# A decoder step on one core: key transposes issued half a turn ahead in the merged run, rings of six and seven buffers, and three smaller edits

## The chip, the cores and the metric

The kernel runs on one core of one Trainium2 chip. The metric is the device time of one execution in microseconds (us). Before the change three runs gave 1215.03, 1215.15 and 1216.07, a median of 1215.15.

## What is computed

One inference step of one decoder layer over 544 tokens: 512 of a new prompt, and 8 x 4 tokens that extend 8 cached sequences of 2048 rows each. Everything is float32.

```python
x = x + 0.5 * swiglu(rmsnorm(x, norm_ffn1[l]), ffn1_w_in[l], ffn1_w_out[l])
m, k, v, lf, s_fin = token_mix(rmsnorm(x, norm_mix[l]), w_in_mix[l], fox_f_bias[l], lbs[l], ...)
x = x + m
x = x + 0.5 * swiglu(rmsnorm(x, norm_ffn2[l]), ffn2_w_in[l], ffn2_w_out[l])
return rmsnorm(x, norm_final), ...

def token_mix(...):
    p = h @ w_in
    o_a, s_fin = hgrn2(a_q, a_f, a_i, a_g, lb, hgrn_gain, state0)     # 4 heads, 128 x 128 state each
    o_f = headnorm(attend(q, k, v, logf), fox_gain)                   # 8 heads of 64
    out = jnp.concatenate([o_a, o_f], axis=-1) @ w_out
```

`attend` is forgetting attention (FoX): causal over the prompt, and for the cached sequences over 16 pages of 128 rows each, found through a page table. Model width is 1024, the feed-forward width 2816.

## The kernel before, in words

**Stages.** All 544 tokens stay in SBUF with the model's axis on the partitions (`xT`). In order: feed-forward 1, the mixer's input projection, the **merged run** (both kinds of heads together, about 549 us to 785 us of the span), the output projection, feed-forward 2, the final norm. Each float32 product of the large matrices is made as three products of high and low parts. The feed-forward's input matrices go through blocks of seven products instead of eight (`seven_products`, its matmuls on L2434, 3696 of them); the other large products are on L2283.

**The merged run.** It is 73 turns, `x` from 0 to 72, and each of the five engines has its own loop over them (`mix_tensor`, `mix_scalar`, `mix_vector`, `mix_gpsimd`, `mix_sync`). The order of the calls in such a loop is the order of the work on that engine; semaphores tie the engines together. The pieces of a turn on TensorE:

- `levels_tensor` (L842 and lines up to L902 with the heads): level products of one HGRN2 head, in blocks of 32 by 32. Heads start at turns 2, 11, 20 and 29.
- `keys_tensor` (L1081): eight 128 x 128 transposes that turn a half set of cached key pages into `d_keysT`'s source in PSUM. A set is four pages (1 MB), 32 sets in all, two turns each.
- `products_tensor`: scores of the cached keys (L1164, four matmuls of 256 columns) interleaved with cached values times probabilities (L1179, four of 512). Both use 32 columns of the array at a time.
- `rows_tensor` and `late_rows_tensor`: small transposes of probabilities (L1116, L1119, L1133), scores of the new keys (L1106), log forget values (L1091, L1094).
- `outputs_tensor` (L1148): a sequence's attention output brought into the layout of `mix_projT`; 32 columns of the array at a time.
- `heads_tensor`, `states_tensor` (L868 to L990): HGRN2 heads and the cached sequences' states, mostly on the full array.
- from turn 43 on the prompt's FoX attention in 24 units: scores (L1009), three turns on for the transposes of the probabilities (L1049), then values (L1029, 32 columns at a time), and a norm (L1058).
- `gated_product` (L2283): the first products of the output projection, in turns 69 to 72.

**Who copies.** Keys leave PSUM through ScalarE (L1415, `keys_scalar`), both halves up to turn 35; from turn 36 one half goes through VectorE (L1899, `keys_vector`). The transposes of turn x wait for the copies of turn x - 1, and the copies wait for the scores two turns back. On ScalarE a FoX turn is: copy of transposed probabilities (L1367), copy of keys (L1415), exponentials (L1385), then the decode part (L1437 to L1458). VectorE finds the row maxima first (L1813 for FoX, L1877 for the cached rows).

**Loads.** SP issues them: key sets into a ring of five places of four pages (`key_set`), value pairs (two pages, 0.5 MB) into a ring of six (`value_pair`), each after the matmul that frees its place. The first sets wait until the input projection has freed the tiles whose space they take.

**The probe.** Ahead of the forget gate's products, two small transposes (L2378, L2379) and three VectorE operations (L1971, L1973, L1975) compare a transpose in the `fp32r` format with one in `fp32` and add 1e30 times the difference to the forget values.

## Time and profile before

| | |
|---|---|
| median of three runs | 1215.15 us |
| the profiled execution's own time | 1216.32 us |
| its span, first to last instruction | 1214.2 us |
| TensorE busy | 1197.8 us (99%) |
| VectorE busy | 882.4 us (73%) |
| ScalarE busy | 581.4 us (48%) |
| GpSimd busy | 103.5 us (9%) |
| DMA over the span | 177.33 MB, mean 146 GB/s |
| DMA in the busiest slices of the merged run | 341 to 379 GB/s |

The page gives the busy time of each engine in one profiled execution. Matmuls overlap in the array and their ends are modelled, so a TensorE that is busy all the time can still be slowed by what happens between two of them: the distance between starts tells more than the sum of busy time.

### The profile page before, as it was taken

The page shows a single profiled execution, that of the slowest core. Times are in us where ns is not written, and L with a number is a line of the kernel's source. Part 1 is how long each engine was busy: PE and PEld are TensorE (multiplying, and loading weights), DVE is VectorE, ACT ScalarE, POOL GpSimd, SP SyncE. Part 2 cuts the span into 40 slices and gives each one's busy share as a digit, 9 for nine tenths or more (in the row PEclk, how much of TensorE's full clock was granted, in tenths as well). Part 3 has the DMA queues.
Part 4 walks back from the last instruction along what each step waited for, and adds up shares of the span by engine and source line. Part 5 has one row for each costly group of instructions (what it writes and reads, how often), then busy time and mean ns, then how long its engine had stood idle before and what let it go on. Part 6 is the DMA issues. An engine that isn't in the chain of part 4 may idle for free.

```text
span 1214.2 us, 29130 instructions
## 1 busy us (share of the span) xinstructions
PE 1197.8 (99%) x11543; PEld 1126.8 (93%) x11543; DVE 882.4 (73%) x1666; ACT 581.4 (48%) x1085; POOL 103.5 (9%) x249
## 2 busy tenths in 40 slices
PE   8999999999999999999999999999999999999998
PEld 8999999999999999997667676699999999999998
DVE  6889838847959799757676676645799748838944
ACT  6354424523434245537676776634255425414534
POOL 1000000000002100001312522123000000000000
PEclk9999999999999999999999999999999999999999
DMA  8133333233333444476999997532143233232322
GB/s 211 56 87 105 114 96 84 84 112 103 93 100 122 149 116 108 113 261 206 341 360 371 349 379 255 204 105 70 53 118 99 88 96 105 88 113 78 96 79 75
DMA packets 195630, 177.33 MB, mean 146 GB/s; under 512 B 11921, under 2 KB 157874, under 8 KB 195250
## 3 DMA queue, kind: packets, MB, share of 16 engines
q1 hardware_dynamic: 194338, 171.93, 45.0%
q0 software_dynamic: 1104, 3.67, 0.8%
q8 instruction: 85, 1.39, 0.5%
q14 instruction: 39, 0.32, 0.1%
q10 hardware_dynamic: 64, 0.02, 0.0%
HBM read 164.42 MB, written 11.16 MB: 145 GB/s over the span
## 4 chain that ended last, share of the span: by engine, by line
PE 92%; DVE 2%; issue 2%; ACT 2%; DMA 0%; POOL 0%; ACTq 0%; DVEq 0%
PE ps L2434 38%; PE ps L2283 37%; PE ps L1081 3%; PE ps L1164 3%; PE ps L2524 2%; PE ps L1179 2%; PE ps L1009 1%; PE ps L842 1%; PE ps L1049 1%; PE ps L1029 1%; DMA gain_rows<-in_norm_final 0%; PE ps L990 0%; PE ps L879 0%; PE ps L2266 0%; PE ps L888 0%
## 5 line engine op out<-in xcount | busy, mean ns | idle before, releaser
L2434 PE MATMUL ps<-b_lo,z_hi 128*128 128x272 f32 x1232 | 357.5, 290 | 0.0
L2434 PE MATMUL ps<-b_hi,z_lo 128*128 128x272 f32 x1008 | 290.7, 288 | 0.0
L2434 PE MATMUL ps<-b_hi,z_hi 128*128 128x272 f32 x1008 | 290.3, 288 | 0.0
L2434 PEld LDWEIGHTS ps<-b_lo,z_hi 128*128 128x128 f32 x1232 | 231.4, 188 | 0.0
L2434 PEld LDWEIGHTS ps<-b_hi,z_hi 128*128 128x128 f32 x1008 | 190.2, 189 | 0.0
L2434 PEld LDWEIGHTS ps<-b_hi,z_lo 128*128 128x128 f32 x1008 | 189.8, 188 | 0.0
L2581 ACT ACTIVATE w_hi<-w_raw 128x1536 fp32r<-128x1536 f32 (+2 forms) x48 | 74.7, 1556 | 161.9 <-PE ps L2283 161.9
L2283 PE MATMUL ps<-g_hi,w_hi 128*128 128x272 f32 x704 | 148.1, 289 | 0.3 <-DVE g_lo L2922 0.3
L2283 PE MATMUL ps<-g_lo,w_hi 128*128 128x272 f32 x704 | 147.6, 288 | 0.0
L2283 PE MATMUL ps<-g_hi,w_lo 128*128 128x272 f32 x704 | 146.8, 287 | 0.0
L3054 DVE SCALAR_TENSOR_TENSOR xT<-ps,xT 128x544 f32<-128x544 f32 x70 | 47.3, 717 | 97.9 <-PE ps L2283 97.9
L2977 DVE TENSOR_TENSOR z_lo<-z_sum,z_hi 128x1024 fp32r<-128x1024 f32 x132 | 113.1, 861 | 0.0
L2283 PEld LDWEIGHTS ps<-g_hi,w_hi 128*128 128x128 f32 x704 | 110.9, 188 | 0.8 <-DVE g_lo L2922 0.8
L2283 PEld LDWEIGHTS ps<-g_lo,w_hi 128*128 128x128 f32 x704 | 111.5, 189 | 0.0
L2283 PEld LDWEIGHTS ps<-g_hi,w_lo 128*128 128x128 f32 x704 | 111.2, 188 | 0.0
L2872 DVE TENSOR_TENSOR w_lo<-w_raw,w_hi 128x1536 fp32r<-128x1536 f32 (+2 forms) x47 | 89.7, 1908 | 15.2 <-ACT w_hi L2581 15.0
L2659 ACT ACTIVATE z_gate<-z_gate 128x272 f32<-128x272 f32 x36 | 15.5, 431 | 163.6 <-DVE z_gate L3047 163.6
L2977 DVE TENSOR_TENSOR z_lo<-w_raw,z_hi 128x1024 fp32r<-128x1024 f32 x88 | 83.6, 950 | 0.0
L2609 ACT ACTIVATE z_hi<-w_raw 128x1024 fp32r<-128x1024 f32 x44 | 46.5, 1056 | 60.8 <-PE ps L2283 56.7
L2954 DVE TENSOR_TENSOR z_sum<-w_raw 128x1024 f32<-128x1024 f32 x44 | 53.7, 1220 | 20.8 <-PE ps L2434 16.6
L1164 PE MATMUL ps<-d_keysT,d_queries 128*32 128x256 f32 x512 | 68.1, 385 | 0.0
L1179 PE MATMUL ps<-d_values,d_probT 128*32 128x512 f32 x248 | 65.7, 604 | 0.4 <-issue 0.4
(442 smaller groups left out, 2446.2 us busy)
## 6 DMA issues: line engine op xcount, KB each, us to landing
w_raw<-in_ffn_w_in SPq DMA_DIRECT2D x87, 512.0 KB, 5.0
d_keys<-in_cache_k SPq DMA_DIRECT2D x128, 256.0 KB, 5.5
d_values<-in_cache_v SPq DMA_DIRECT2D x124, 256.0 KB, 5.8
w_raw<-in_ffn_w_out SPq DMA_DIRECT2D x48, 384.0 KB, 3.7
w_raw<-in_w_in_mix SPq DMA_DIRECT2D x28, 512.0 KB, 4.8
w_raw<-in_ffn_w_out SPq DMA_DIRECT2D x16, 256.0 KB, 3.0
w_raw<-in_w_out_mix SPq DMA_DIRECT2D x8, 512.0 KB, 6.0
x_scratch<-xT SPq DMA_DIRECT2D x1, 2176.0 KB, 7.6
```

The lines of the kernel that those rows point to most:

```text
L1081: mm = pe.transpose(ps[:, B_KT + k, m * PAGE:(m + 1) * PAGE].bitcast(F32R), d_k_moved[n % K_RING][:, m, j * P:(j + 1) * P], ident_r[:, :])
L1164: mm = pe.matmul(ps[g * NR:(g + 1) * NR, B_S, pp * 2 * PAGE:(pp + 1) * 2 * PAGE], d_q[b % 2][:, j * NR:(j + 1) * NR], keys, start=(j == 0) ...
L1179: pe.matmul(out, d_pT[b % 2][:, half, k, q * NR:(q + 1) * NR], src[:, q, :], start=(k == 0), stop=(k == 3), skip_group_check=True).then_in ...
L2283: mm = pe.matmul(bank(4 * j + 2 * t + half), wp, xp[:, k, half * HALF:(half + 1) * HALF], start=(k == 0 and wp is w[0] and xp is x_hi), st ...
L2434: mm = pe.matmul(bank(out), w[j][:, a, k * P:(k + 1) * P], x, start=(k == 0 and n_pass == 0 and not more), stop=(k == KB - 1 and n_pass == ...
L2524: mm = pe.matmul(bank(4 * j + 2 * t + half), wp, normal_columns(k, half)[low], start=(k == 0 and n == 0), stop=(k == KD - 1 and n == 2))
L2581: nc.scalar.activation(w_hi[j][:, 0:kt * UC], w_raw[j][:, 0:kt * UC], ACT.Copy).then_inc(w_hi_ready, 1)
L2609: nc.scalar.activation(z_hi[j][:, A11:A12 + 1, :], z_raw[j][:, 0:2, :], ACT.Copy).then_inc(z_his, 1)
L2872: nc.vector.tensor_tensor(w_lo[j][:, 0:kt * UC], w_raw[j][:, 0:kt * UC], w_hi[j][:, 0:kt * UC].bitcast(F32), ALU.subtract).then_inc(w_lo_r ...
L2954: nc.vector.tensor_tensor(z_sum[j][:, S3:S1 + 1, :], z_raw[j][:, 0:4:3, :], z_raw[j][:, 2:3, :].to_broadcast([P, 2, BLOCK]), ALU.add).then ...
L2977: return nc.vector.tensor_tensor(z_lo[j][:, out, :], src, z_hi[j][:, out, :].bitcast(F32), ALU.subtract)
L3054: op = nc.vector.scalar_tensor_tensor(x, unit_psum(j, t), weight, x, ALU.mult, ALU.add)
```

## The change

1. **Order on TensorE.** In each turn the key transposes are those of the next turn, and they stand behind the products, the outputs and the FoX values instead of ahead of them; `keys_tensor(pe, 0)` stands ahead of the loop. The small rows stay ahead of the products only in turns where they are narrow (turn 4 and those with x % 8 = 1). FoX values move ahead of late rows, of the gated product and of the heads.
2. **ScalarE and VectorE.** The key copies are those of the next turn. On ScalarE they stand behind the exponentials instead of ahead of them, on VectorE behind the decode part and the heads.
3. **Rings.** Six places for key sets, seven for value pairs. The new places lie in SBUF that is free because `dynamic_dma_scratch_size` goes from its default of 16384 to 4096. Set 0 and pair 0 are loaded ahead of the first wait of `mix_sync`. Late loads of `xT` and the output weights wait for other sets.
4. **Probe.** It is removed with its constants.
5. **`seven_products`.** The same twelve matmuls per product, with the three passes outside and the four k steps inside.

```diff
-        K_RING, V_RING = 5, 6
+        K_RING, V_RING = 6, 7
-        K_AT = (M_AT[0], M_AT[1], X0 + KD // 2 * ROW, M_AT[2], X0)
+        SPARE_AT = top[0]
+        top[0] += 4 * (SET_PAGES + 2) * D_FX
+        K_AT = (SPARE_AT, X0 + KD // 2 * ROW, M_AT[0], M_AT[1], M_AT[2], X0)
...
@@ mix_sync
             batch_pages(sp, 0, pages)
+            key_set(sp, 0, pages)
+            value_pair(sp, 0, pages)
             sp.wait_ge(mm_done, 2 * P_MIX_OUT - 2)
-            for w in range(V_RING):
+            for w in range(1, V_RING):
                 value_pair(sp, w, pages)
             sp.wait_ge(w_lo_ready, 2 * P_MIX_OUT)
-            for n in range(3):
+            for n in range(1, 4):
                 key_set(sp, n, pages)
             sp.wait_ge(mm_done, 2 * P_MIX_OUT - 1)
-            key_set(sp, 3, pages)
+            key_set(sp, 4, pages)
...
                 if x == 0:
-                    key_set(sp, 4, pages)
+                    key_set(sp, 5, pages)
...
                 if x == 66:
-                    sp.wait_ge(kT_done, 4 * 30)
+                    sp.wait_ge(kT_done, 4 * DB * SETS)
...
                     if x == 62 + 2 * j:
-                        sp.wait_ge(kT_done, 4 * (DB * SETS - 1 + j))
+                        sp.wait_ge(kT_done, 4 * (DB * SETS - 5 + j))
                         load_out(j)
@@ mix_tensor
             pe.wait_ge(drained, 2 * P_MIX_OUT - 1)
+            keys_tensor(pe, 0)
+            pe.wait_ge(drained, 2 * P_MIX_OUT)
+            pe.wait_ge(gates_done, 2 * H_HG + 1)
             for x in range(TURNS):
+                narrow_rows = x == 4 or x % 8 == 1
                 levels_tensor(pe, x)
-                keys_tensor(pe, x)
-                if x == 0:
-                    pe.wait_ge(drained, 2 * P_MIX_OUT)
-                    pe.wait_ge(gates_done, 2 * H_HG + 1)
-                if x != 3:
+                if narrow_rows:
                     rows_tensor(pe, x)
                 products_tensor(pe, x)
-                if x == 3:
+                outputs_tensor(pe, x)
+                fox_values_tensor(pe, x)
+                keys_tensor(pe, x + 1)
+                if not narrow_rows:
                     rows_tensor(pe, x)
                 late_rows_tensor(pe, x)
-                outputs_tensor(pe, x)
...
                 if TURNS - H_HG <= x:
                     gated_product(x - (TURNS - H_HG))
-                fox_values_tensor(pe, x)
                 heads_tensor(pe, x)
@@ mix_scalar
                 fox_copy_scalar(act, x)
-                keys_scalar(act, x)
                 fox_exp_scalar(act, x)
+                keys_scalar(act, x + 1)
                 decode_scalar(act, x)
@@ mix_vector
                 fox_max_vector(dve, x)
-                keys_vector(dve, x)
                 fox_vector(dve, x)
...
                 if x:
                     heads_vector(dve, x)
+                keys_vector(dve, x + 1)
                 rows_vector(dve, x)
@@ forget_products
-                pe.wait_ge(const_ready, 3)
-                pe.transpose(ps[:, 7, HALF + 32:HALF + 32 + P].bitcast(F32R), xT_moved[:, 0, 0:P], ident_r[:, :])
-                pe.transpose(ps[:, 7, HALF + 32 + P:HALF + 32 + P + 64], xT[0:64, 0, 0:P], ident[0:64, 0:64])
@@ seven_products
-                    for k in range(KB):
-                        for n_pass, (w, x) in enumerate(((z_hi, b_hi(s, b)[:, k, :]), (z_hi, b_lo(s, b)[:, k, :]),
-                                                          (z_lo, b_hi(s, b)[:, k, :]))):
-                            mm = pe.matmul(bank(out), w[j][:, a, k * P:(k + 1) * P], x,
+                    for n_pass, (w, x) in enumerate(((z_hi, b_hi(s, b)), (z_hi, b_lo(s, b)), (z_lo, b_hi(s, b)))):
+                        for k in range(KB):
+                            mm = pe.matmul(bank(out), w[j][:, a, k * P:(k + 1) * P], x[:, k, :],
...
-    nc = bacc.Bacc("TRN2", target_bir_lowering=False, num_devices=1)
+    nc = bacc.Bacc("TRN2", target_bir_lowering=False, num_devices=1, dynamic_dma_scratch_size=4096)
```

The lines of the merged run are three to five higher in the changed kernel (L842 is L845 there, L1081 is L1084, L1415 is L1419). Buffer numbers at the end of names differ by one or two.

TensorE in a level turn before the change (L842 level products, L1081 key transposes, L1164 and L1179 cached scores and values, L879 and L979 full-array products of a head and of a state):

```order
L879 MATMUL ps<-h_values,h_k_nat 128x128 x4
L842 MATMUL ps<-h_q_190,h_k_188 32x32 x16
L1081 MATMUL ps<-ident_rounded,d_keys_moved_163 128x128 x8
L1164 MATMUL ps<-d_keysT,d_queries_179 32x256 x2
L1179 MATMUL ps<-d_values_166,d_probT_175 32x512 x2
L1164 MATMUL ps<-d_keysT,d_queries_179 32x256 x2
L979 MATMUL ps<-ident,s_y 128x128
L842 MATMUL ps<-h_q_190,h_k_188 32x32 x16
```

The same place after it:

```order
L882 MATMUL ps<-h_values,h_k_nat 128x128 x4
L845 MATMUL ps<-h_q_191,h_k_189 32x32 x16
L1167 MATMUL ps<-d_keysT,d_queries_180 32x256 x2
L1182 MATMUL ps<-d_values_169,d_probT_176 32x512 x2
L1167 MATMUL ps<-d_keysT,d_queries_180 32x256 x2
L1084 MATMUL ps<-ident_rounded,d_keys_moved_161 128x128 x8
L982 MATMUL ps<-ident,s_y 128x128
L845 MATMUL ps<-h_q_191,h_k_189 32x32 x16
```

The level products now have the cached products, also 32 wide, behind them, and the key transposes stand next to the full-array product.

TensorE in a FoX turn before (L1009 scores, L1049 transposes, L1029 values):

```order
L1009 MATMUL ps<-k_aug_229,q_aug_227 128x384
L1081 MATMUL ps<-ident_rounded,d_keys_moved_163 128x128 x8
L1164 MATMUL ps<-d_keysT,d_queries_179 32x256 x2
L1179 MATMUL ps<-d_values_167,d_probT_175 32x512 x2
L1164 MATMUL ps<-d_keysT,d_queries_179 32x256 x2
L1029 MATMUL ps<-v_nat,probT_233 32x64 x16
L1049 MATMUL ps<-ident,prob_232 128x128 x3
L1009 MATMUL ps<-k_aug_229,q_aug_227 128x512
```

And after:

```order
L1012 MATMUL ps<-k_aug_230,q_aug_228 128x384
L1167 MATMUL ps<-d_keysT,d_queries_180 32x256 x2
L1182 MATMUL ps<-d_values_167,d_probT_176 32x512 x2
L1167 MATMUL ps<-d_keysT,d_queries_180 32x256 x2
L1032 MATMUL ps<-v_nat,probT_234 32x64 x16
L1084 MATMUL ps<-ident_rounded,d_keys_moved_158 128x128 x8
L1052 MATMUL ps<-ident,prob_233 128x128 x3
L1012 MATMUL ps<-k_aug_230,q_aug_228 128x512
```

The key transposes stand between the values and the transposes of the probabilities.

ScalarE in two FoX turns before (L1367 transposed probabilities, L1415 keys, L1385 exponentials, L1437 and L1458 decode):

```order
L1367 ACTIVATE probT_233<-ps 128x512
L1415 ACTIVATE d_keysT<-ps 128x512
L1385 ACTIVATE prob_231,fx_sum<-ps,fx_neg_max 128x384
L1367 ACTIVATE probT_234<-ps 128x384
L1415 ACTIVATE d_keysT<-ps 128x512
L1385 ACTIVATE prob_232,fx_sum<-ps,fx_neg_max 128x512
L1437 ACTIVATE d_prob,d_sums<-ps,d_shift 64x512
```

And after:

```order
L1371 ACTIVATE probT_234<-ps 128x512
L1389 ACTIVATE prob_232,fx_sum<-ps,fx_neg_max 128x384
L1419 ACTIVATE d_keysT<-ps 128x512
L1371 ACTIVATE probT_235<-ps 128x384
L1389 ACTIVATE prob_233,fx_sum<-ps,fx_neg_max 128x512
L1419 ACTIVATE d_keysT<-ps 128x512
L1441 ACTIVATE d_prob,d_sums<-ps,d_shift 64x512
```

The copy of the keys now waits in ScalarE's queue behind the exponentials, which wait for VectorE's row maxima.

## Rows read from the trace of the kernel before

**Rows 1.** The page: busy time of each engine, and the granted clock in 40 slices.
```profile
PE 1197.8 (99%) x11543; PEld 1126.8 (93%) x11543; DVE 882.4 (73%) x1666; ACT 581.4 (48%) x1085; POOL 103.5 (9%) x249
...
PEclk9999999999999999999999999999999999999999
```
**Rows 2.** Chain of waits, the feed-forward's and in-projection's products (start us, us, what).
```profile
89.73 63.57 PE ps L2434 x504
153.31 36.07 PE ps L2283 x288
```
**Rows 3.** Two stretches of the merged run (columns PE, PEld, DVE, ACT, POOL, clock, DMA, GB/s).
```profile
625.00:655.00 30.00, 29.74 (x542) 21.41 (x540) 20.41 (x92) 21.04 (x62) 7.92 (x24) 1.00 1.01 366
690.00:721.00 31.00, 30.08 (x470) 21.53 (x467) 22.62 (x73) 22.29 (x59) 9.73 (x36) 1.00 1.04 377
```
**Rows 4.** Timeline of PE, two level turns (start us, us, what, [idle <- releaser]).
```profile
639.24 0.88 PE L1081 MATMUL ps<-ident_rounded,d_keys_moved 128*128 128x128 f32 x8
640.05 0.41 PE L1164 MATMUL ps<-d_keysT,d_queries 128*32 128x256 f32 x2
...
641.04 0.33 PE L979 MATMUL ps<-ident,s_y 128*128 128x128 f32 x1
...
641.69 0.88 PE L1081 MATMUL ps<-ident_rounded,d_keys_moved 128*128 128x128 f32 x8
642.50 0.41 PE L1164 MATMUL ps<-d_keysT,d_queries 128*32 128x256 f32 x2
...
643.39 0.54 PE L1148 MATMUL ps<-d_weights,d_out 128*32 128x32 f32 x32
```
**Rows 5.** Timeline of PE: a key group with a full-array group behind it.
```profile
581.88 0.88 PE L1081 MATMUL ps<-ident_rounded,d_keys_moved 128*128 128x128 f32 x8
582.60 0.47 PE L1190 MATMUL ps<-d_new_values,d_probT_new 96*128 96x512 f32 x1
```
**Rows 6.** Chain of waits: one group of four transposes in two neighbourhoods.
```profile
650.54 0.59 PE ps L990 x4
...
666.44 0.44 PE ps L990 x4
```
**Rows 7.** Timeline of PE around the probe.
```profile
401.29 0.42 PE L2378 MATMUL ps<-ident_rounded,xT_moved 128*128 128x128 f32 x1
...
401.85 0.53 PE L2382 MATMUL ps<-xT,w_forget_gained 128*8 128x136 f32 x11
```
**Rows 8.** Waits of PE (waited for: us in total, times, longest us).
```profile
PE ps L1029 <- ACT probT L1367: 1.9, 3, 0.8
PE ps L902 <- ACT h_k_nat L1269: 1.3, 1, 1.3
...
PE ps L1081 <- ACT d_keysT L1415: 1.1, 2, 0.7
```
**Rows 9.** Timeline of PE: the longest wait for transposed probabilities.
```profile
710.64 0.54 PE L1029 MATMUL ps<-v_nat,probT 128*32 128x64 f32 x24 [0.65 <-ACT probT L1367]
```
**Rows 10.** Timeline of PE, the last turns.
```profile
781.39 0.54 PE L1029 MATMUL ps<-v_nat,probT 128*32 128x64 f32 x24
...
783.76 0.66 PE L1029 MATMUL ps<-v_nat,probT 128*32 128x64 f32 x32 [0.48 <-ACT probT L1367]
```
**Rows 11.** Timeline of PE: first and last of 21 key groups.
```profile
685.41 0.89 PE L1081 MATMUL ps<-ident_rounded,d_keys_moved 128*128 128x128 f32 x8
...
752.87 1.20 PE L1081 MATMUL ps<-ident_rounded,d_keys_moved 128*128 128x128 f32 x8
```
**Rows 12.** Timeline of all engines in one FoX turn, rows of ScalarE and TensorE.
```profile
717.82 0.49 ACT L1367 ACTIVATE probT<-ps 128x384 f32<-128x384 f32 x1 [0.45 <-PE ps L1049]
...
718.97 0.60 ACT L1415 ACTIVATE d_keysT<-ps 128x512 f32<-128x512 f32 x1 [0.67 <-PE ps L1081]
...
719.53 0.69 ACT L1385 ACTIVATE prob<-ps,fx_neg_max 128x512 f32<-128x512 f32 x1
...
720.10 0.51 PE L1029 MATMUL ps<-v_nat,probT 128*32 128x64 f32 x24
```

More of the change, by code:

```diff
@@ L84, in build @@
         xT = at("xT", [P, KD, T], F32, X0)
-        probe_t = const("probe", [H_FX, 64])
-        xT_moved = at("xT_moved", [P, KD, T], F32R, X0)
         n_hi = [at(f"n{f + 1}_hi", [P, KD, T], F32R, Z0 + 24 * f * ROW) for f in range(2)]
@@ L471, in value_slot @@
             r = RING_PAIRS.index(w)
-            return d_v[r % V_RING], dv_landed[r % V_RING], 32 * (r // V_RING + 1)
+            return d_v[r % V_RING], dv_landed[r % V_RING], DV_FROM[r % V_RING] + 32 * (r // V_RING + 1)
         def values_through(b, half):
@@ L508, in build @@
                 for n, a in enumerate((M_AT[2], M_AT[4]))]
+        d_v.insert(0, at("d_values6", [P, 2, D_FX], F32, SPARE_AT + 4 * SET_PAGES * D_FX))
         d_kT = at("d_keysT", [P, 2, 2, SET_PAGES * PAGE], F32, M_AT[3])
@@ L623, in build @@
             "lf_landed", "lf_scan", "tot_done", "suf_ready", "suf_stored"))
-        dk_landed, DK_FROM = [sem(f"dk_landed{n}") for n in range(3)] + x_landed[2:4], (0, 0, 0, 16, 16)
-        dv_landed = [sem(f"dv_landed{n}") for n in range(V_RING)]
+        dk_landed, DK_FROM = [sem(f"dk_landed{n}") for n in range(3)] + x_landed[2:5], (0, 0, 0, 16, 16, 16)
+        dv_landed, DV_FROM = [x_landed[5]] + [sem(f"dv_landed{n}") for n in range(1, V_RING)], (16,) + 6 * (0,)
         sfx_landed = [sem(f"sfx_landed{n}") for n in range(2)]
@@ L1494, in mix_scalar @@
             nc.scalar.activation(halves(pT[:, T_FV + 3, :]), unit_psum(1, 1), ACT.Copy).then_inc(gates_done, 1)
+            keys_scalar(act, 0)
             for x in range(TURNS):
@@ L1968, in forget_first_vector @@
             dve.wait_ge(ff_ready, 1)
-            moved = ps[0:H_FX, 7, HALF + 32:HALF + 32 + 64]
-            plain = ps[0:H_FX, 7, HALF + 32 + P:HALF + 32 + P + 64]
-            nc.vector.tensor_copy(probe_t[:, :], plain).then_inc(ff_ready, 1)
-            dve.wait_ge(ff_ready, 2)
-            nc.vector.tensor_tensor(probe_t[:, :], moved, probe_t[:, :], ALU.subtract).then_inc(ff_ready, 1)
-            dve.wait_ge(ff_ready, 3)
-            nc.vector.scalar_tensor_tensor(ffT[:, 0:64], probe_t[:, :], 1e30, ffT[:, 0:64], ALU.mult,
-                                           ALU.add).then_inc(ff_ready, 1)
-            dve.wait_ge(ff_ready, 4)
             nc.vector.tensor_scalar(fx_z[:, :], ffT[:, :], f_bias[:, 0:1], None, ALU.add).then_inc(fx_step, 1)
```

## Prediction, made before the changed kernel ran

> **What bounds the kernel now.** I read the page first, then the chain of waits, the table of TensorE's waits, stretches of the merged run, and last the timeline of TensorE from group to group. The page shows TensorE busy 99% of the span at the full granted clock in all 40 slices [rows 1]. The next engine, VectorE, has 73%. So whatever does not change TensorE's queue can only matter as a wait of TensorE. The chain confirms it: 504 matmuls of the seven products take 63.57 us, 126.1 ns each, and 288 on L2283 take 36.07 us, 125.2 ns each [rows 2]. The loads don't bound the merged run even where they are densest: at a DMA share of 1.01 and 366 GB/s TensorE is busy 29.74 of 30.00 us, and no row of its waits names a DMA of keys or values [rows 3, 8]. All its waits for ScalarE together are 1.9 + 1.3 + 1.1 us and a few tenths [rows 8]. A change of order has little idle time to win, then. It can win only in what stands between two groups, which busy time hides.
>
> That is the reading to learn here. The eight key transposes take 0.81 us from their start to that of the 32-column scores behind them (639.24 to 640.05) [rows 4], but 0.72 where a full-array group stands behind (581.88 to 582.60) [rows 5]. The products take 0.99 us up to a full-array group (640.05 to 641.04) and 0.89 up to a 32-column one (642.50 to 643.39) [rows 4]. The same four transposes of L990 take 0.59 us between 32-column neighbours and 0.44 between full ones [rows 6]. So a full group between 32-column ones costs 0.15 us more by its own length (L990), and the products ahead of it 0.10 more (0.99 against 0.89): 0.25 for the pair of changes in how the array is cut, 0.125 for one. L990 alone would give 0.15 for the pair. I take 0.25, since the products and the keys are the very groups that move.
>
> **The change part by part.** I reckon against the profiled execution, 1216.32 us with a span of 1214.2; it stands 1.17 us above the median, and I apply the sum to the median, 1215.15.
>
> *Key transposes behind the products.* Before, a level turn goes level products (32), keys (full), products (32), full group, level products. Now the keys stand next to the full group, and the products next to the level products. Where a turn has a wide group, one pair of changes goes; where it has none, the levels and products now touch as well but the keys still stand alone, so nothing goes. FoX turns keep their count: scores, products and values, keys, transposes, scores. Counted over the issue order of the whole merged run, with neighbouring groups sorted into full array, 32 columns, 64 rows and 32 rows, there are 225 changes before and 194 after. That is 31 fewer, by 0.125 us: **-3.9 us**. The lower bound is -1.0: what remains if the keys' 0.09 is paid to any group behind them.
>
> The Trainium skill (TensorEngine Tiling (Array Packing), Tiling Modes) says that changing the tiling mode drains the engine. By that rule all 31 changes are worth their price, and the sum stays at -3.9 for this part; a price tied to the keys alone would make it -1.0. The 0.72 against 0.81 us agrees with the rule, but from one neighbourhood only.
>
> *Waits for key copies.* TensorE waits twice, 1.1 us in all, until ScalarE has copied the previous keys [rows 8]. With the keys a block of products later, the copy has some 0.9 us more. **-1.1**, and at worst 0.
>
> *The wait of L902.* It waits 1.3 us once for ScalarE's normalised output [rows 8], with the next keys queued behind it. Now those keys, 0.81 us of work, run ahead of it. **-0.8**, between 0 and -1.3.
>
> *FoX values earlier.* They stand ahead of the keys, so by 0.81 us earlier against the copy of the transposed probabilities. At 710.64 they already wait 0.65 us [rows 9], so this wait grows by up to 0.8: **+0.8**. A usual one has cover: the copy from 717.82 takes 0.49, ends at 718.31, and its values start at 720.10, so 1.0 us is left after the shift [rows 12]. Those of the last turns have none (next).
>
> *The tail.* In turns 69 to 72 the gated product stood between the products and the FoX values, 1.0 us of cover. It is now behind them. The values at 781.39 follow the gated product at once, and those at 783.76 wait 0.48 us [rows 10]. I charge 1.3 us for both: the first loses its 1.0 us of cover, the second a part. **+1.3**, between 0 and +2.
>
> *Turn 0.* The keys of turn 1 now stand ahead of the first state transposes. Their 0.81 us delay that chain by between 0 and 0.81; half is **+0.4**.
>
> *The probe.* From its first transpose at 401.29 to the first gate matmul at 401.85 is 0.56 us, on the path [rows 7]. **-0.5**. The three small VectorE operations behind it lie beside gate products.
>
> *The passes in `seven_products`.* 3696 matmuls at the same shape. Those on L2283 and L2434 differ by 0.9 ns each [rows 2], so I bound the effect by 3696 x 0.9 ns = 3.3 us either way and take **0**: the same matmuls with the same operands, each weight tile still used once.
>
> *Rings and early loads.* No TensorE wait on a key or value load exists [rows 8], so **0**. Each load is issued a ring's length ahead of its use, which hides it; with no cover left it would have shown there as a wait. A first set earlier also helps nothing while nothing waits. The smaller scratch could delay GpSimd's own transfers; they are few, and I take 0 there too. On SP the load of `xT` at turn 66 now waits for the last key transposes, which are over by turn 62, so nothing is held up behind it; the output weights wait for sets used earlier than before.
>
> The sum: -3.9 - 1.1 - 0.8 + 0.8 + 1.3 + 0.4 - 0.5 = -3.8, **1211.3 us**. A measurement of this kernel can tell about 0.2%, 2.4 us, from no change: faster means below 1212.7, slower above 1217.6.
>
> **The rivals.**
>
> A. *The new order also dissolves the other waits in the middle.* For it: they are short and lie where ScalarE still catches up. The waits at L1029 go (-1.9 in place of +0.8) and that of L902 wholly (0.5 more): -3.8 - 2.7 - 0.5 = -7.0, 1208.1 us. Against it: the values move towards the copy, not away.
>
> B. *The keys' price goes with them.* If the 0.09 us behind the transposes is paid to any full group too, the order gains 1.0 instead of 3.9: 1215.15 - 0.9 = 1214.2 us, no change. For it: only one neighbourhood shows 0.72.
>
> C. *The saved time comes back as waits of the FoX values.* If four more copies between turn 50 and the end have no slack, four more waits of up to 0.8 come on top, +3.2: 1214.5 us. For it: the last turns are tight [rows 10]. Against: the cached products ahead of the values are unchanged.
>
> D. *ScalarE becomes the bound of the FoX half, and it is slower.* The key copy (0.60 us) stood ahead of the exponential (0.69 us) and filled the time in which ScalarE waits for VectorE's maxima [rows 12]. Now it stands behind it (and VectorE's half of the keys behind its decode part), and the next key transposes wait for it, with everything of TensorE's next turn queued behind them. A turn lasts 3.37 us there (20 turns from 685.41 to 752.87 [rows 11]), and ScalarE is busy 22.29 of 31.00 us [rows 3], so 0.95 us of a turn is free. The rival decides once the maximum's wait and the misplaced copy together use up that 0.95. If each of the 20 turns then pays half the exponential, 0.35 us: +7.0, 1218.3 us. Against: the keys have moved later by about the same 0.8 us, and the next keys are a whole turn away.
>
> E. *The order of passes changes the pace* of 3696 matmuls by up to 0.9 ns each, 3.3 us: 1208.0 or 1214.6 us. For it: no row shows the new order on this line. Against it: operands, shapes and the number of weight loads are the same.
>
> **How the numbers follow.** The forecast gets 0.43, A 0.13, B 0.12, C 0.12, D 0.16, E 0.04. The likeliest is 1211.3, with 1.7 us of its own either way from the tail, turn 0 and the price of 0.125 (0.15 for a pair would give -2.3 in place of -3.9). Faster: 0.39 of the forecast's 0.43, A, and half of E, 0.54. Within 0.2%: the other 0.04, B, C and half of E, 0.30. Slower: D, 0.16. The range goes from 1207.0, a little under A, to 1217.0, over B and C and short of D, which with a little of A is the fifth left out.
>
> **What would show it right or wrong.** In the profile after: a full-array group between 32-column ones that ran alone is gone, and keys followed by a full-array group take 0.72 us, not 0.81. The products followed by keys take 0.99. The wait on L1081 for the key copy is gone; L1029 waits more, near 710 and after 780. Pace on L2434 is again 126.1 ns. It is wrong if the keys wait for the copy in turn after turn from 43 on (D), if TensorE waits for keys or values in memory, if the keys take 0.81 before every neighbour (B), or if a stage outside the merged run changes by more than half a microsecond.

## The result, and the profile after

The changed kernel takes **1228.72 us**, the median of four runs (1227.15 to 1232.19), against 1215.61 for the kernel before beside it. The ratio is 1.011, with a 95% interval of 1.0089 to 1.0132. It is slower by 13 us where 1211.3 was forecast, and lies outside the range of 1207.0 to 1217.0. The profiled execution took 1232.19 us, its span 1230.1.

The page, busy time and granted clock:

```profile
PE 1201.0 (98%) x11541; PEld 1123.5 (91%) x11541; DVE 882.5 (72%) x1663; ACT 582.0 (47%) x1085; POOL 104.6 (9%) x249
...
PEclk9999999999999999999999989999999999999999
```

TensorE's busy time grew by 3.2 us, the span by 15.9. So most of the time went into TensorE standing still. The clock row shows what never was in the trace before: one slice below full speed [rows 1]. The chain of waits over the large products (start, length, what) shows no loss there:

```profile
89.88 63.42 PE ps L2426 x504
153.31 36.07 PE ps L2279 x288
```

504 matmuls of the seven products take 63.42 us instead of 63.57, and 288 on L2279 take the same 36.07 [rows 2]. The whole loss is in the merged run. I measured where by the start of each turn's cached scores (L1164, L1167 after), eight matmuls a turn (the part above says four; 512 of them over 64 turns make eight):

| start of the scores in turn | before | after | difference |
|---|---|---|---|
| 1 | 551.97 | 551.62 | -0.4 |
| 42 | 682.21 | 686.01 | +3.8 |
| 64 | 756.39 | 771.19 | +14.8 |
| last matmul | 1209.11 | 1224.98 | +15.9 |

The HGRN2 half loses 4.2 us, the FoX half 11.0, the rest 1.1. Stretches of the merged run (PE, PEld, DVE, ACT, POOL busy, clock, DMA share, GB/s):

```profile
560.00:570.00 10.00, 8.14 (x134) 5.30 (x132) 5.46 (x28) 4.60 (x11) 0.00 (x0) 0.83 0.55 185
690.00:700.00 10.00, 9.57 (x74) 5.79 (x74) 4.99 (x17) 4.90 (x16) 1.44 (x7) 0.83 1.06 390
690.00:721.00 31.00, 26.91 (x372) 17.66 (x373) 18.12 (x58) 18.73 (x51) 7.32 (x24) 0.90 0.94 342
720.00:730.00 10.00, 10.00 (x114) 7.06 (x107) 3.29 (x12) 4.64 (x14) 0.00 (x0) 0.74 0.74 244
```

From 690 to 721 us TensorE is busy 26.91 of 31.00 us where it was 30.08 [rows 3]. The granted clock averages 0.83, 0.83 and 0.74 in three stretches of 10 us. Each stands at or behind a wait of TensorE of 1.7 us or more: 1.85 us at 561.7, 1.67 at 688.7, 3.06 at 716.5. So these waits are paid a second time, in matmuls that then run partly at the lower of the two levels; in the trace of the order alone, below, the clock falls at the two later places again. The length of a wait alone doesn't settle it, though. e10 and e12, the same program up to turn 41, both wait 1.74 us just before 599.5 us: over 599 to 609 us the granted clock of e10 is 0.83, that of e12 1.00. Over the whole FoX half (686.01 to 771.19 us) the granted clock is 0.94, so at most 0.06 x 85.2 = 5.1 us of that half's 11.0 is clock, by estimate. TensorE's waits (total, times, longest):

```profile
PE ps L1032 <- ACT probT L1371: 5.7, 4, 3.1
PE ps L905 <- ACT h_k_nat L1273: 2.7, 2, 1.7
PE ps L845 <- issue: 2.4, 2, 1.9
PE ps L1012 <- ACT prob L1389: 2.3, 4, 0.7
PE ps L1167 <- issue: 1.5, 1, 1.5
...
PE ps L1084 <- ACT d_keysT L1419: 0.7, 1, 0.7
```

L1032 waits 5.7 us for the transposed probabilities, where L1029 waited 1.9; L905 waits 2.7, where L902 waited 1.3; the scores L1012 wait for the exponentials four times; and there are two waits for nothing the profile shows ("issue") of 1.9 and 1.5 us, inside a group of matmuls [rows 8]. The wait for ScalarE's key copy, in the middle of the run before, has gone, but one of 0.7 stands at its start.

**What the forecast gain did.** TensorE in two level turns after the change:

```profile
643.87 0.46 PE L845 MATMUL ps<-h_q,h_k 128*32 128x32 f32 x32
644.15 0.40 PE L1167 MATMUL ps<-d_keysT,d_queries 128*32 128x256 f32 x2
...
645.23 0.89 PE L1084 MATMUL ps<-ident_rounded,d_keys_moved 128*128 128x128 f32 x8
645.95 0.30 PE L982 MATMUL ps<-ident,s_y 128*128 128x128 f32 x1
...
646.47 0.40 PE L1167 MATMUL ps<-d_keysT,d_queries 128*32 128x256 f32 x2
...
655.43 0.40 PE L1167 MATMUL ps<-d_keysT,d_queries 128*32 128x256 f32 x2
...
656.44 0.88 PE L1084 MATMUL ps<-ident_rounded,d_keys_moved 128*128 128x128 f32 x8
657.16 0.62 PE L993 MATMUL ps<-ident,mix_projT 128*128 128x128 f32 x4
```

The keys take 0.72 us (645.23 to 645.95) ahead of a full-array group, not 0.81, so the price goes with the change of cut. The level products take 0.28 ahead of the cached products, where they took 0.39 ahead of the keys (641.30 to 641.69 before). But the products take 1.08 us ahead of the keys, more than the 0.99 they took ahead of L979 [rows 4]. The turn from scores to scores is 2.32 us instead of 2.45 (640.05 to 642.50): 0.13 for the pair of changes, not 0.25. This turn is one of the dearer ones: ahead of the keys the products take 1.01 us at 655.43, and in the HGRN2 half, right behind 32 level products, 0.99 to 1.11, with a median of 1.02. With 1.00 a pair is worth 0.11 + 0.09 = 0.20.

**The long wait.** The longest one, in time order on all engines:

```profile
710.65 0.88 PE L1084 MATMUL ps<-ident_rounded,d_keys_moved 128*128 128x128 f32 x8
...
711.56 0.69 DVE L1904 COPY d_keysT<-ps 128x512 f32<-128x512 f32 x1 [1.41 <-PE ps L1084]
...
711.71 1.02 PE L1012 MATMUL ps<-k_aug,q_aug 104*128 104x512 f32 x2
...
712.88 0.40 PE L1167 MATMUL ps<-d_keysT,d_queries 128*32 128x256 f32 x1
...
713.59 0.71 DVE L1882 CUSTOM_DVE_ANT_0 ps<-ps,d_suffix 64x512 f32<-64x512 f32 x1
...
714.96 0.52 PE L1052 MATMUL ps<-ident,prob 128*128 128x128 f32 x3
715.01 0.70 DVE L1818 CUSTOM_DVE_ANT_0 ps<-ps,fx_mask 128x512 f32<-128x512 f32 x1
...
715.91 0.69 ACT L1389 ACTIVATE prob<-ps,fx_neg_max 128x512 f32<-128x512 f32 x1 [3.50 <-DVE fx_neg_max L1818]
...
716.59 0.59 ACT L1419 ACTIVATE d_keysT<-ps 128x512 f32<-128x512 f32 x1
...
717.20 0.68 ACT L1441 ACTIVATE d_prob<-ps,d_shift 64x512 f32<-64x512 f32 x1
...
718.00 0.59 ACT L1462 ACTIVATE d_out<-ps 64x512 f32<-64x512 f32 x1
718.49 0.61 ACT L1361 ACTIVATE q_aug<-mix_projT 64x512 f32<-64x512 f32 x1
719.01 0.47 ACT L1371 ACTIVATE probT<-ps 128x384 f32<-128x384 f32 x1
...
719.53 0.87 PE L1032 MATMUL ps<-v_nat,probT 128*32 128x64 f32 x24 [3.06 <-ACT probT L1371]
```

And the same place in the kernel before:

```profile
701.34 1.09 PE L1081 MATMUL ps<-ident_rounded,d_keys_moved 128*128 128x128 f32 x8
...
702.47 0.69 DVE L1899 COPY d_keysT<-ps 128x512 f32<-128x512 f32 x1
...
704.71 0.71 DVE L1877 CUSTOM_DVE_ANT_0 ps<-ps,d_suffix 64x512 f32<-64x512 f32 x1
...
706.00 0.40 PE L1164 MATMUL ps<-d_keysT,d_queries 128*32 128x256 f32 x1
...
706.61 0.70 DVE L1813 CUSTOM_DVE_ANT_0 ps<-ps,fx_mask 128x512 f32<-128x512 f32 x1
...
707.51 0.69 ACT L1385 ACTIVATE prob<-ps,fx_neg_max 128x512 f32<-128x512 f32 x1 [1.36 <-DVE fx_neg_max L1813]
...
710.12 0.47 ACT L1367 ACTIVATE probT<-ps 128x384 f32<-128x384 f32 x1
```

Read both against the start of the scores of turn 49 (712.88 after, 706.00 before). VectorE's row maximum of the cached scores (L1882, before L1877) starts 0.71 us after it, before it started 1.29 us ahead of it. What came ahead of it in VectorE's queue is the key copy L1904: it waits for the transposes of 710.65, which now stand behind the products. It starts 1.32 us ahead of the scores, before 3.53, and from it to the maximum are 2.03 us, before 2.24: the queue is the same, only its start is late. The FoX maximum (L1818) follows 2.13 us after the scores instead of 0.61, the exponential (L1389) 3.03 instead of 1.51. ScalarE had waited 3.50 us for it. Behind it in ScalarE's queue stand the key copy, the decode exponential, `d_out` and `q_aug`, then the copy of the transposed probabilities at 719.01, for which TensorE waits 3.06 us. Its transposes (714.96) had long been done, so it waited for its place in the queue and not for its data. From the exponential to this copy are 3.10 us, before 2.61 (707.51 to 710.12), with the key copy now between them. Before, TensorE waited 0.65 us at this place [rows 9]. So the copy comes 2.01 us later against the scores: 1.52 came through VectorE's maxima, 0.49 was added in ScalarE's queue.

### The profile page after: what moved, and what is told of

The parts are those of the page before. It is cut to its first block, busy times and chain, and to the rows that moved or that the text cites. A ratio compares the mean times of both kernels' runs of the same rounds, so it can differ in the third digit from the quotient of the medians.

```text
span 1230.1 us, 29122 instructions
## 1 busy us (share of the span) xinstructions
PE 1201.0 (98%) x11541; PEld 1123.5 (91%) x11541; DVE 882.5 (72%) x1663; ACT 582.0 (47%) x1085; POOL 104.6 (9%) x249
## 4 chain that ended last, share of the span: by engine, by line
PE 91%; issue 3%; DVE 2%; ACT 2%; DMA 0%; POOL 0%; ACTq 0%; DVEq 0%
PE ps L2426 38%; PE ps L2279 36%; PE ps L1084 3%; PE ps L1167 3%; PE ps L2516 2%; PE ps L1182 1%; PE ps L845 1%; PE ps L1012 1%; PE ps L1032 1%; DMA gain_rows<-in_norm_final 0%; PE ps L1052 0%; PE ps L899 0%; PE ps L891 0%; PE ps L882 0%; PE ps L993 0%
## 5 line engine op out<-in xcount | busy, mean ns | idle before, releaser
L2426 PE MATMUL ps<-b_lo,z_hi 128*128 128x272 f32 x1232 | 204.8, 288 | 0.0
L2426 PEld LDWEIGHTS ps<-b_lo,z_hi 128*128 128x128 f32 x1232 | 173.9, 188 | 0.0
L2426 PE MATMUL ps<-b_hi,z_hi 128*128 128x272 f32 x1008 | 167.7, 288 | 0.0
L2426 PE MATMUL ps<-b_hi,z_lo 128*128 128x272 f32 x1008 | 167.7, 288 | 0.0
L2279 PE MATMUL ps<-g_hi,w_hi 128*128 128x272 f32 x704 | 148.0, 289 | 0.3 <-DVE g_lo L2914 0.3
L2279 PE MATMUL ps<-g_lo,w_hi 128*128 128x272 f32 x704 | 147.6, 288 | 0.0
L2279 PE MATMUL ps<-g_hi,w_lo 128*128 128x272 f32 x704 | 146.8, 287 | 0.0
L2426 PEld LDWEIGHTS ps<-b_hi,z_hi 128*128 128x128 f32 x1008 | 142.5, 188 | 0.0
L2426 PEld LDWEIGHTS ps<-b_hi,z_lo 128*128 128x128 f32 x1008 | 142.4, 188 | 0.0
L2279 PEld LDWEIGHTS ps<-g_hi,w_hi 128*128 128x128 f32 x704 | 110.9, 188 | 0.8 <-DVE g_lo L2914 0.8
L2279 PEld LDWEIGHTS ps<-g_lo,w_hi 128*128 128x128 f32 x704 | 111.5, 189 | 0.0
L2279 PEld LDWEIGHTS ps<-g_hi,w_lo 128*128 128x128 f32 x704 | 111.2, 188 | 0.0
L1419 ACT ACTIVATE d_keysT<-ps 128x512 f32<-128x512 f32 x100 | 55.7, 595 | 40.6 <-PE ps L1084 40.6
L1167 PE MATMUL ps<-d_keysT,d_queries 128*32 128x256 f32 x512 | 69.6, 391 | 1.8 <-issue 1.5
L1084 PEld LDWEIGHTS ps<-ident_rounded,d_keys_moved 128*128 128x128 f32 x512 | 48.4, 142 | 22.5 <-issue 19.5
```

Source lines behind the costliest of these rows:

```text
L1084: mm = pe.transpose(ps[:, B_KT + k, m * PAGE:(m + 1) * PAGE].bitcast(F32R), d_k_moved[n % K_RING][:, m, j * P:(j + 1) * P], ident_r[:, :])
L1167: mm = pe.matmul(ps[g * NR:(g + 1) * NR, B_S, pp * 2 * PAGE:(pp + 1) * 2 * PAGE], d_q[b % 2][:, j * NR:(j + 1) * NR], keys, start=(j == 0) ...
L1419: nc.scalar.activation(d_kT[:, x % 2, k, :], ps[:, B_KT + k, :], ACT.Copy).then_inc(kc_act, 1)
L2279: mm = pe.matmul(bank(4 * j + 2 * t + half), wp, xp[:, k, half * HALF:(half + 1) * HALF], start=(k == 0 and wp is w[0] and xp is x_hi), st ...
L2426: mm = pe.matmul(bank(out), w[j][:, a, k * P:(k + 1) * P], x[:, k, :], start=(k == 0 and n_pass == 0 and not more), stop=(k == KB - 1 and ...
```

## Experiments

Theory 1: the key copies wait for transposes that now come late in the turn, and hold up what is queued behind them. The rivals: the deeper rings crowd the DMA queues; ScalarE's order; the place of the FoX values. Differences are to the kernel before beside them. "HGRN2" and "FoX" are the profiled execution's differences over turns 1 to 42 and 42 to 64, by the start of the scores; each is one execution, the median is of several.

| kernel | median us | ratio (95%) | HGRN2 | FoX |
|---|---|---|---|---|
| changed kernel | 1228.72 | 1.0110 (1.0089 to 1.0132) | +4.2 | +11.0 |
| e1 order only | 1228.63 | 1.0114 (1.0097 to 1.0131) | -0.2 | +10.3 |
| e2 rings only | 1215.73 | 1.0006 (0.9996 to 1.0016) | -0.2 | +0.1 |
| e3 probe and passes | 1213.35 | 0.9985 (0.9976 to 0.9995) | +0.3 | -0.6 |
| e4 ScalarE's copy ahead of exponentials | 1235.35 | 1.0156 (1.0128 to 1.0183) | +1.4 | +19.8 |
| e5 both copies home | 1238.92 | 1.0197 (1.0180 to 1.0214) | +17.9 | +4.5 |
| e6 VectorE's copy home | 1222.74 | 1.0057 (1.0041 to 1.0074) | +1.9 | +3.9 |
| e7 values late | 1223.06 | 1.0061 (1.0044 to 1.0078) | +0.8 | +7.7 |
| e8 keys home | 1215.63 | 1.0003 (0.9993 to 1.0013) | -0.6 | +0.3 |
| e9 e6 and e7 together | 1224.16 | 1.0072 (1.0056 to 1.0087) | +0.8 | +7.8 |
| e10 no rings | 1228.73 | 1.0098 (1.0082 to 1.0114) | +3.0 | +10.2 |
| e11 keys ahead of levels | 1219.58 | 1.0031 (1.0019 to 1.0042) | +3.9 | -0.3 |
| e12 new order, then old | 1220.05 | 1.0031 (1.0020 to 1.0043) | +1.5 | +3.1 |
| e13 e6, ScalarE's copy last | 1229.59 | 1.0117 (1.0101 to 1.0132) | +10.7 | +2.9 |
| e14 all copies on ScalarE | 1226.04 | 1.0095 (1.0079 to 1.0112) | -0.9 | +7.1 |
| e15 passes only | 1214.27 | 0.9989 (0.9980 to 0.9998) | +0.2 | -0.5 |

### The parts: e1, e2, e3

e1 is the kernel before with the hunks of `mix_tensor`, `mix_scalar` and `mix_vector`; e2 with those of rings, loads and scratch; e3 with those of probe and passes.

> Only the new order on TensorE, ScalarE and VectorE; the rings, the loads, the probe and the pass order as before. Theory 1 (VectorE's queue: its key copy now waits for transposes that come behind the products, and the row maxima and exponentials of the next turn are queued behind it): nearly all of the 13 us are the order's, so 1227 to 1231 us, with the long wait of L1029 near turn 51 and the granted clock below 1 there again. Theory 2 (the deeper rings crowd the DMA queues, so that TensorE's instructions arrive late): the order alone gives about what was forecast for it, 1212 to 1217 us.

> Only the rings of six and seven, the early loads and the smaller GpSimd scratch; order as before. Theory 1: 1214 to 1217 us, no change. Theory 2: 1220 us or more, with waits for issue inside groups of matmuls as at 563 and 603 us of the changed kernel.

> Only the probe removed and the passes outside the k steps in the seven products. From the two traces: the seven products take 63.42 instead of 63.57 us for 504 matmuls, 1.1 us over 3696, and the probe 0.5: 1213.5 to 1214.2 us by either theory.

The order alone makes all of the loss, 13.4 us. The rings alone are within the noise. The small parts gain 1.8. The waits of e1 (L1029, L1009 and L902 are its lines) and two stretches of it:

```profile
PE ps L1029 <- ACT probT L1368: 5.7, 4, 3.0
PE ps L1009 <- ACT prob L1386: 2.3, 4, 0.7
PE ps L902 <- ACT h_k_nat L1270: 1.7, 1, 1.7
```

```profile
680.00:690.00 10.00, 8.15 (x79) 4.97 (x78) 5.56 (x17) 6.11 (x16) 2.42 (x11) 0.85 1.01 358
716.00:722.00 6.00, 6.00 (x91) 4.08 (x79) 1.44 (x6) 2.49 (x7) 0.00 (x0) 0.72 1.01 383
```

The waits for ScalarE are those of the changed kernel but for one of L902 less, and the granted clock is down to 0.85 and 0.72 around and behind the waits of 1.68 and 3.05 us. TensorE had stood still just ahead of each. Over the FoX half the granted clock is 0.96, at most 3.4 us of the 10.3. Up to turn 42 the order costs nothing in this trace (-0.2 us).

### ScalarE's or VectorE's queue: e4, e5, e6, e13, e14

e4 puts ScalarE's copy ahead of the exponentials again:

```diff
-                fox_exp_scalar(act, x)
                 keys_scalar(act, x + 1)
+                fox_exp_scalar(act, x)
```

> The changed kernel with one call moved: on ScalarE the copy of the next turn's keys stands ahead of the exponentials again. Theory 1 (VectorE's queue sets it): within 2 us of the changed kernel, 1227 to 1231 us. Rival (ScalarE's order is the cause, case D of the prediction): at most 1222 us. Against both: the copy now makes the exponentials wait for transposes that come late in TensorE's turn, so it can also be slower than 1231.

It got 6.6 us slower. Theory 1 and the rival both had it at 1231 or less, and only the remark at the end foresaw the direction. Now the exponentials too wait for late transposes: the scores L1012 wait for them twelve times, 8.4 us in all, and FoX is +19.8 us. So the change had put ScalarE's copy at a better place than its old one, given the new order on TensorE.

e5 moves both copies half a turn further, to turn x for the keys of turn x; e6 does so on VectorE alone:

```diff
@@ mix_scalar, e5 only
-            keys_scalar(act, 0)
...
                 fox_copy_scalar(act, x)
+                keys_scalar(act, x)
                 fox_exp_scalar(act, x)
-                keys_scalar(act, x + 1)
@@ mix_vector, e5 and e6
+                keys_vector(dve, x)
                 fox_vector(dve, x)
...
-                keys_vector(dve, x + 1)
```

> The changed kernel, TensorE's new order kept, with the copies of the keys on ScalarE and VectorE where they were: those of turn x in turn x, ahead of the exponentials and of the FoX vector work. The transposes of turn x are then over half a turn before their copy is due. Theory 1 (in-order queues: a copy placed in the same turn as its late transposes holds up the row maxima and exponentials behind it): the 3.1 us wait of L1032 near turn 51 goes and with it the fall of the granted clock; 1214 to 1220 us. Rival (the FoX values come too early for the copy of the transposed probabilities, wherever the key copies stand): still above 1224 us.

> The changed kernel with VectorE's key copy alone back at its old place (that of turn x in turn x), ScalarE's left behind the exponentials. Theory 1, with VectorE as the queue that matters: most of the gain of the kernel with both copies moved back, below 1222 us. If instead ScalarE's place matters as much, 1224 us or more.

e5 failed the expectation of theory 1, at 1238.9 us. Its rival had it above 1224 us, but for waits of the FoX values, and they fell to 0.9 us at most. The long wait is gone, and FoX is down to +4.5, but there the keys of the next turn wait for the copy of these, all through the HGRN2 half:

```profile
PE ps L1084 <- ACT d_keysT L1419: 17.2, 19, 2.2
```

ScalarE comes to the copy in turn x only after its work for heads and states of that turn. e6 shows VectorE by itself: 1222.7 us, between the two expectations (below 1222, and 1224 or more), and **6.0 us of the 13**. FoX is down to +3.9, from 11.0 in the changed kernel and 10.3 in e1, and no part of the merged run has a granted clock below 1.00. Its trace shows the cause undone:

```profile
706.80 0.71 DVE L1882 CUSTOM_DVE_ANT_0 ps<-ps,d_suffix 64x512 f32<-64x512 f32 x1
...
707.65 0.40 PE L1167 MATMUL ps<-d_keysT,d_queries 128*32 128x256 f32 x1
...
708.90 0.70 DVE L1818 CUSTOM_DVE_ANT_0 ps<-ps,fx_mask 128x512 f32<-128x512 f32 x1
...
709.80 0.69 ACT L1389 ACTIVATE prob<-ps,fx_neg_max 128x512 f32<-128x512 f32 x1 [2.63 <-DVE fx_neg_max L1818]
```

The row maximum starts 0.85 us ahead of the scores again, the FoX maximum 1.25 us behind them and the exponential 2.15, against 3.03 in the changed kernel and 1.51 before. The keys now wait for VectorE's copy four times, 2.4 us in all (0.82 and 1.08 the longest), so the place has its own price.

e13 is e6 with ScalarE's copy behind its decode part, e14 the changed kernel with `KEYS_BY_SCALAR = 64`.

> The changed kernel with VectorE's key copy at its old place (1222.7 us so far) and ScalarE's copy moved further back, behind its decode part. Theory 1 in its plain form (whatever stands behind a late copy in a queue is late, and the decode exponentials and the copy of the transposed probabilities stand behind it): 1219 to 1221 us. Rival (the keys themselves are what is late now): the wait of L1084 for ScalarE's copy grows, 1224 us or more.

> The changed kernel with all key copies on ScalarE, none on VectorE. If VectorE's queue alone made the loss: below 1224 us although ScalarE gets 0.6 us more work a turn. If ScalarE has no room for it in a FoX turn (22 of 31 us busy before, 28 copies of 0.6 us more): above 1230 us.

e13 went as its rival said: the keys themselves are late, 10 waits of L1084, 8.5 us, nearly all in the HGRN2 half. So this later place for ScalarE's copy is worse than the one that the change chose. In e14, with VectorE's queue relieved and ScalarE's loaded, FoX is +7.1 in its fastest execution, but TensorE waits 5.6 us for transposed probabilities as before, in eight waits instead of four. 1226.0 us lies between the two expectations, and its interval overlaps that of the changed kernel, so e14 shows no gain clear of the noise. By e6 VectorE's queue is a large part, nearly half by the medians, and not the whole.

### The other moves: e7, e8, e9

e7 puts the FoX values back, e9 is e7 with e6, and e8 puts the key transposes and copies back but leaves rows, outputs and values in their new places.

```diff
@@ e7, e9
-                fox_values_tensor(pe, x)
                 keys_tensor(pe, x + 1)
...
+                fox_values_tensor(pe, x)
                 heads_tensor(pe, x)
@@ e8
                 levels_tensor(pe, x)
+                keys_tensor(pe, x)
...
-                keys_tensor(pe, x + 1)
... (copies as in e5)
```

> The changed kernel with the FoX values back behind the gated product, right ahead of the heads, so behind the next keys. Theory 1: the values gain 0.9 us and more of cover, but what comes late (the maxima behind the key copy) stays late, so the wait moves to the scores or the transposes: 1222 to 1228 us. Rival (the values' place is the cause): 1218 us or less, no wait at L1032 over 0.5 us.

> The changed kernel with the key transposes and their copies back where they were in the turn (transposes of turn x ahead of the products of turn x), but rows, outputs and FoX values in their new places. Theory 1 (the place of the key transposes and their copies is the cause): 1213 to 1217 us. Rival (the other moves of the order cost as much): 1219 us or more, with waits at L1032 for transposed probabilities.

> The changed kernel with two edits together: VectorE's key copy at its old place, and the FoX values behind the gated product, right ahead of the heads. Alone they gave 6.0 and 5.7 us of the 13. If they take away different waits: 1216 to 1219 us. If both take away the same long wait of turn 51 with its loss of clock: 1220 to 1222 us.

e8 is the clean answer: with key transposes and copies home the rest of the change leaves 1215.6 us, level with the kernel before, and FoX is +0.3. It carries the small parts too (-1.8), so the other moves cost some 2 us; 0.8 of it shows after turn 64, in the tail. e7 gains 5.7 us, without the 3 us wait, and still stands 7.5 us above the kernel before: the early FoX values alone are not the cause either. e9 does not add the two up: 1224.2, no better than either, and above both of its expectations (1222 at most). Both edits take away the same wait of 3 us. In e9 the keys wait for VectorE's copy (five times, 2.9 us, the longest 1.17 and 1.07) without the FoX values ahead of them, and over 686 to 696 us, behind a wait of 1.29 us, its granted clock is 0.83; e6 has a wait of the same length there and a clock of 1.00.

### The forecast gain by itself: e10, e11, e12

e10 is the changed kernel without the rings' hunks. e11 and e12 are e3 with other orders:

```diff
@@ e11, mix_tensor
+                keys_tensor(pe, x)
+                if x == 0: ...
                 levels_tensor(pe, x)
-                keys_tensor(pe, x)
-                if x == 0: ...
@@ e12: the new order for x < 42, the old one from there on
+        SWITCH = 42
```

> The changed kernel without its rings: new order, probe removed, new pass order, but five and six places, the loads and the scratch as before. By the sum of the single parts (order +13.4, small ones -1.8): 1226.8 us. If the rings add to the waits for instructions only together with the new order: 1 to 3 us under the changed kernel, with no wait for issue of over 1 us near 562 and 602 us.

> The kernel before with the two small parts (probe, passes) and one exchange on TensorE: the key transposes of a turn stand ahead of its level products instead of behind them. Level and cached products then touch as in the changed kernel, while the transposes and copies stay early. If the price of a change of cut is real (2 x 0.125 us a turn in some 15 to 25 turns): 1209.5 to 1212 us. If it is nothing, or is lost again in waits for the key copies: 1213 to 1215 us.

> The kernel before with the two small parts, the new order up to turn 41 and the old order from turn 42 on (rings as before). The trace of the order alone stood level with the kernel before at turn 40, so 1212 to 1215 us. Above 1218 would mean that the loss doesn't belong to the FoX half.

e10 is no faster than with the rings. Its 1.9 us over the sum of single parts are no more than the half width of its interval, and it has a wait for issue of 1.74 us just before 599.5 us, where its expectation had none with the smaller rings. e11, meant to be the better version, failed, at 1219.6 us where neither of its expectations went above 1215: it gives up only 0.4 us of distance between a turn's keys and the copy of the last ones, and pays for it at once (waits, total, times, longest):

```profile
PE ps L1079 <- ACT d_keysT L1413: 4.0, 3, 1.7
```

Those 4.0 us were 1.1 before [rows 8]. e12 missed its expectation too: 1220.1 us where 1212 to 1215 were expected, and above the 1218 that would speak against a loss in the FoX half alone. It stands +1.5 us over the HGRN2 half, so even there the new order gains nothing net. The FoX half loses 3.1, and there the trace has one wait of the heads for ScalarE of 2.6 us, at the change of order, with a granted clock of 0.83 behind it (687 to 697 us). What the new order costs outside the FoX turns is then not settled: -0.2 us in e1's trace, +1.5 in e12's, of which a wait for issue of 1.74 us is part. Neither e11 nor e12 beats e3.

### The passes: e15

> The kernel before with the passes outside the k steps in the seven products, nothing else. By the two traces 504 of these matmuls take 63.42 instead of 63.57 us, so 3696 give 1.1 us: 1214.0 to 1214.7 us. With the probe's 0.5 us that would make the 1.8 us measured for the two together.

e15 gives 1.2 us, as the pace of its trace says (63.42 us for 504). The rest of e3's 1.8 would be the probe's, some 0.6, which is within the noise.

## Why the prediction was wrong, point by point

**The step that failed** is "FoX values earlier" (+0.8), the only charge for the FoX half: it compared the earlier use with a copy of the transposed probabilities that stays where it was. It does not stay. The prediction asked what is queued behind the moved transposes on TensorE, but not what is queued behind the moved copies on VectorE and ScalarE, the row maxima and exponentials of the next turn. They came 1.5 us later against the scores (exponential of turn 49), and +0.8 became 10.3 us over the FoX half (e1). These queues are a term that the sum put at nothing. e1 and e8 show that it is the place of keys and copies, e6 that VectorE's queue carries 6.0 us of it, e4 that ScalarE's place matters too, and e7 that the values' own place is not enough to explain it.

- **Rival D** came nearest, at 0.16: a copy queued behind other work. But it had it on ScalarE, at its old-to-new place, and its sign did not come: from turn 43 on the keys do not wait for their copies turn after turn (1.1 us over the whole run, L1084). e4 shows the opposite for that place, and e6 puts 6.0 us on VectorE, which D named in brackets only. Its price, 7.0 us, lacked the clock, which takes at most 5.1 us of the changed kernel's FoX half and 3.4 of e1's.
- **Changes of cut, -3.9.** Mechanism right, size wrong. The keys take 0.72 us ahead of a full group (so rival B is out), but the products still have a full-array group behind them, the keys, so the 0.10 that the prediction counted for them is not saved. What is saved is 0.09 at the keys and 0.11 at the level products, less what the products take longer: 0.13 a pair in the turn shown, 0.18 with the median of 1.02, so -2.0 to -2.8 us for 31 changes, by estimate. None of it is left in a time: over the HGRN2 half e1 stands at -0.2 us, with new waits of TensorE there, of 0.77 us for VectorE (L1106) and 0.77 for a load of states (L914) among them. The rule of the Trainium skill (TensorEngine Tiling (Array Packing), Tiling Modes), that changing the mode drains the engine, fits both traces; the size it does not give.
- **Waits for key copies, -1.1.** Those at 592 and 620 us are gone; one of 0.67 at the start is new, and two of 0.4 us in all wait for VectorE's copy. So the term gave nothing.
- **The wait of L902, -0.8.** Wrong sign: it grew from 1.3 to 1.7 us (e1), and in the changed kernel a second one joined it. The keys ran ahead of it as forecast, but ScalarE's output came later. With VectorE's copy home it is 1.29 us again (e6, e9), and with all copies on ScalarE 2.5 (e14), so it hangs on both queues.
- **The tail, +1.3.** After turn 64 the changed kernel loses 1.1 us and e1 1.5. The values wait as forecast:

```profile
796.41 0.54 PE L1032 MATMUL ps<-v_nat,probT 128*32 128x64 f32 x24 [0.95 <-ACT probT L1371]
...
799.25 0.65 PE L1032 MATMUL ps<-v_nat,probT 128*32 128x64 f32 x32 [0.69 <-ACT probT L1371]
```

- **Turn 0, +0.4.** e1 stands at +0.3 us at the first scores.
- **Probe, -0.5; rings, 0.** About -0.6 from e3 and e15; e2 gives 0.5 us more with an interval that holds 0.
- **Passes, 0.** They gained 1.2 us, inside the bounds of 3.3: the term was mis-sized.
- **C** came in kind (values wait, 5.7 us in all) but as a consequence, not for want of cover alone. **A** did not come.

**What stays open.** With VectorE's copy home 3.9 us of the FoX half remain (e6). Its waits there are for transposed probabilities and for VectorE's copy, and of the runs with late keys none took them away without another wait in their place. Of the clock's share there is only the upper bound, and what decides whether it falls behind a given wait is open.

## What to carry to other kernels

Where a step is issued later in a turn, look first at who copies or reads its result, and then at everything that stands behind that reader in its queue: here at least 6.0 of the 13 us arose there, and not on the engine whose order was changed. Busy shares of 73% and 48% gave no warning, since the queue was late by its order and not by its load. A long wait can cost more than its length, when the granted clock falls behind it, and it did so behind some waits and not behind others of the same length. Two cures of the same long wait need not add up (e9).

## What the runs showed that I had not expected

**TensorE's instructions arrive late at times.** In the changed kernel TensorE stops within a group of level products, with 19 of 32 done:

```profile
563.50 0.32 PE L845 MATMUL ps<-h_q,h_k 128*32 128x32 f32 x13 [1.85 <-issue]
```

The same row in e14, whose program on all engines is the same up to turn 35:

```profile
561.78 0.32 PE L845 MATMUL ps<-h_q,h_k 128*32 128x32 f32 x13 [0.30 <-issue]
```

1.85 us in one, 0.30 in the other, and 1.30 and 0.82 in e6 and e9, which share that program as well. Near 600 us one of 1.47 stands in the changed kernel, and 0.17 or none in the other three, but 0.93 in e7 and 1.75 in e4, which have the same program up to turn 42. So these waits belong to the single execution. They go with HGRN2 halves that differ by 5 us (+4.2 in the changed kernel to -0.9 in e14), and may be why the runs of one kernel do too (e14: 1223.15 to 1228.55).

What they wait for shows in the queues of the profile:

```profile
q8 instruction: 85, 1.39, 0.5%
```

This queue moves packets of 16 KB of instructions, over the same 16 DMA engines as the loads. One of its packets starts at 561.14 us in the changed kernel, at 559.36 in e14, 560.11 in e6 and 559.84 in e9, and the waits end at 563.50, 561.78, 562.63 and 562.36: always 2.36 to 2.52 us behind it. The same holds near 600 us: 2.26 to 2.55 us in the changed kernel, e4, e7, e10, e12 and e13. By this steady distance TensorE waits for its own instructions there, and the wait is long when their packet starts late.

Why it starts late is open. The rings do not settle it. The kernel before and e1, with the smaller rings, have no such wait at 562 us, and e2, with the deeper ones, has one of 0.80; from 552 to 564 us the changed kernel loads at 300 to 367 GB/s, where the kernel before has a gap (21 GB/s from 556 to 560). But e8 has the deeper rings and 312 to 367 GB/s and no such wait there, and e10 and e12, with the smaller rings, wait 1.74 us near 599.5. And the median of e2 is not slower for it.

**The order of passes matters a little.** The same twelve matmuls with the same weight loads take 0.3 ns less each with the passes outside. What of it is the hand-over between passes was not looked into. The best kernel of the study is e3, the kernel before without the probe and with that order: 1213.35 us, ratio 0.9985 (0.9976 to 0.9995).
